# Two input projections by seven half-block products instead of eight

### What is the reference?

```python
# even layer: h (256 x 1024) @ w_in (1024 x 3072)
q, k, v, dq, dk, dv = split(h @ ev_w_in)      # then rotary, two attentions, @ w_out
# odd layer: h (256 x 1024) @ w_in (1024 x 2608)
q, kc, vc, ks, vs, kw, vw, gates = split(h @ od_w_in)   # then rotary, three attentions, @ w_out
```

### What was edited?

Each tile's product is split into token halves, halves of the 1024 input rows and halves of the 512 columns. It is formed by seven products of half blocks (four matmuls of 128x256 each) in place of eight. VectorE forms the sums of weight blocks (three 128x1024 operations before a tile, one within) and of input blocks (four 128x512 operations at the start of each stage). Three products accumulate on one bank, and ScalarE copies the bank after each of them (`seen`); VectorE adds the copies to the other products. The block sums of the second layer's compressed keys move behind the fourth product of the last tile.

```diff
+        def fast_out(name, j, place, turned_groups):      # ScalarE
+            m, bank = FAST[name] + j, B[j % 2][:, 0:256]
+            for k in range(3):
+                if k == 2:
+                    turned_groups(BETWEEN[name].get((j, 0), ()))
+                products_done(act, m, 2 * k + 1)
+                if k == 0 and j:
+                    act.wait_ge(s["proj_dve"], PROJ_DVE[PROJ[name] + j - 1])
+                a.copy(seen[k], bank).then_inc(s["fast_seen"], 1)
+            tile_ready(act, tile_of(name, j))
+            dst, twice = place(j, 1, 0)
+            a.copy(dst, spread(bank, twice)).then_inc(s["proj_act"], 1)
+            turned_groups(BETWEEN[name].get((j, 1), ()))
...
+        def weight_sums(name, j):                         # VectorE
+            m, n = FAST[name] + j, tile_of(name, j)
+            (b11, b12), (b21, b22) = weight_halves(n)
+            dve.wait_ge(landed[slot_of(n)], LANDED[n])
+            if j:
+                products_done(dve, m - 1, 4)
+            v.tensor_tensor(col_sums[0], b12, b11, ALU.subtract).then_inc(s["col_sum"], 1)
+            dve.wait_ge(s["col_sum"], 4 * m + 1)
+            v.tensor_tensor(col_sums[1], b22, col_sums[0], ALU.subtract).then_inc(s["col_sum"], 1)
+            v.tensor_tensor(b12, b22, b12, ALU.subtract).then_inc(s["col_sum"], 1)
+        def row_sums_made(name):
+            k0 = 4 * (FAST[name] > 0)
+            a11, a12, a21, a22 = (hT[:, 4 * k:4 * k + 4, P * tt:P * (tt + 1)] for tt in range(TT) for k in range(2))
+            v.tensor_tensor(row_sums[0], a21, a22, ALU.add).then_inc(s["row_sum"], 1)
+            dve.wait_ge(s["row_sum"], k0 + 1)
+            v.tensor_tensor(row_sums[1], row_sums[0], a11, ALU.subtract).then_inc(s["row_sum"], 1)
+            v.tensor_tensor(row_sums[2], a11, a21, ALU.subtract).then_inc(s["row_sum"], 1)
+            dve.wait_ge(s["row_sum"], k0 + 2)
+            v.tensor_tensor(row_sums[3], a12, row_sums[1], ALU.subtract).then_inc(s["row_sum"], 1)
+        def fast_begin(name, turned):
+            stage_transposed(dve, turned)
+            trans_evacuated(dve, TRANS[turned])
+            trans_evacuated(dve, TRANS[turned] + 1)
+            weight_sums(name, 0)
+            row_sums_made(name)
+        def fast_out(name, j, place, turned_groups, beside=None):
+            m, n = FAST[name] + j, tile_of(name, j)
+            products, extra = B[2][:, 0:256], B[3][:, 0:256]
+            def put(tt, h, first, second):
+                dst, twice = place(j, tt, h)
+                return v.tensor_tensor(dst, spread(first, twice), spread(second, twice), ALU.add)
+            dve.wait_ge(s["fast_seen"], 3 * m + 1)
+            products_done(dve, m, 2)
+            put(0, 0, seen[0], products).then_inc(s["fast_corner"], 1)
+            b21 = weight_halves(n)[1][0]
+            v.tensor_tensor(b21, b21, col_sums[1], ALU.subtract).then_inc(s["col_sum"], 1)
+            dve.wait_ge(s["fast_seen"], 3 * m + 2)
+            products_done(dve, m, 4)
+            step(v.tensor_tensor(seen[1], seen[1], extra, ALU.add))
+            turned_groups(BETWEEN[name].get((j, 0), ()))
+            if beside is not None:
+                beside()
+            if j + 1 < FAST_TILES[name]:
+                weight_sums(name, j + 1)
+            dve.wait_ge(s["fast_seen"], 3 * m + 3)
+            put(1, 1, seen[2], extra)
+            products_done(dve, m, 6)
+            put(0, 1, seen[1], products).then_inc(s["proj_dve"], 1)
+            turned_groups(BETWEEN[name].get((j, 1), ()))
...
+            for j in range(FAST_TILES[name]):             # TensorE, fast_project
+                m, n, pm = FAST[name] + j, tile_of(name, j), PROJ[name] + j
+                landed_tile(n)
+                (b11, b12), (b21, b22) = weight_halves(n)
+                if j >= 2:
+                    pe.wait_ge(s["proj_act"], PROJ_ACT[pm - 2])
+                if j == 0:
+                    trans_evacuated(pe, TRANS[turned])
+                product(B[j % 2], a11, b11).then_inc(s["fast_product"], 1)
+                if j == 0:
+                    trans_evacuated(pe, TRANS[turned] + 1)
+                else:
+                    pe.wait_ge(s["proj_dve"], PROJ_DVE[pm - 1])
+                product(B[2], a12, b21).then_inc(s["fast_product"], 1)
+                pe.wait_ge(s["row_sum"], k0 + 2)
+                pe.wait_ge(s["col_sum"], 4 * m + 2)
+                pe.wait_ge(s["fast_seen"], 3 * m + 1)
+                product(B[j % 2], s2, t2, True).then_inc(s["fast_product"], 1)
+                product(B[3], s1, t1).then_inc(s["fast_product"], 1)
+                for g in BETWEEN[name].get((j, 0), ()):
+                    between(g)
+                pe.wait_ge(s["row_sum"], k0 + 3)
+                pe.wait_ge(s["col_sum"], 4 * m + 3)
+                pe.wait_ge(s["fast_seen"], 3 * m + 2)
+                product(B[j % 2], s3, b12, True).then_inc(s["fast_product"], 1)
+                pe.wait_ge(s["row_sum"], k0 + 4)
+                pe.wait_ge(s["fast_corner"], m + 1)
+                product(B[2], s4, b22).then_inc(s["fast_product"], 1)
+                pe.wait_ge(s["col_sum"], 4 * m + 4)
+                pe.wait_ge(s["fast_seen"], 3 * m + 3)
+                product(B[j % 2], a22, b21, True).then_inc(tile_used, 1)
+                for g in BETWEEN[name].get((j, 1), ()):
+                    between(g)
...
-        project("evin", 6, hT, turned="h0", between=qk_group)
+        fast_project("evin", "h0", qk_group)
...
-        project("odin", 5, hT, turned="h2", between=qkv_group)
+        fast_project("odin", "h2", qkv_group)
```

More of the change, by code:

```diff
@@ L121 @@
         PROJ_DVE.append((PROJ_DVE[-1] if PROJ_DVE else 0) + _d)
+FAST = {"evin": 0, "odin": 6}
+FAST_TILES = {"evin": 6, "odin": 5}
 QKV_STEP = [1 + (C * _u + C - 1) // 6 for _u in range(6)]
@@ L328, in emit @@
                "odin": {(2, 0): (0, 1), (2, 1): (2, 3), (3, 0): (4, 5), (3, 1): (6, 7)}}
-    def groups_in(name, j):
-        at = BETWEEN[name]
-        return at.get((j - 1, 1), ()) + at.get((j, 0), ())
     def mod_chunk_steps(name, t):
@@ L359, in mod_group_step, with products_done, weight_halves @@
         return None
+    def products_done(eng, m, count):
+        eng.wait_ge(s["fast_product"], 6 * m + count)
+    def weight_halves(n):
+        w = ring[slot_of(n)][:].rearrange("p (c n) -> p c n", n=512)
+        return [[w[:, 4 * k:4 * k + 4, 256 * h:256 * (h + 1)] for h in range(2)] for k in range(2)]
     QKV_COL = (0, 512, 3072)
@@ L531, in emit, with even_place, odd_place, spread @@
         A_parts_flat[:, 3 * D + 512:4 * D]]
+    row_sums = [A_flat[:, 4480 + 512 * k:4992 + 512 * k].rearrange("p (c t) -> p c t", t=P) for k in range(2)] + [
+        OT_flat[:, 1280:1792].rearrange("p (c t) -> p c t", t=P),
+        A_flat[:, 5504:6016].rearrange("p (c t) -> p c t", t=P)]
+    col_sums = [gate[:].rearrange("p (c n) -> p c n", n=256) for gate in (gate1, gate2)]
+    seen = [tmp_flat[:, 256 * k:256 * (k + 1)] for k in range(3)]
+    def even_place(j, tt, h):
+        return pb[:, tt, 512 * j + 256 * h:512 * j + 256 * (h + 1)], False
+    def odd_place(j, tt, h):
+        if j < 2:
+            return even_place(j, tt, h)
+        if h and j > 2:
+            return pb[:, tt, 3072 + 256 * (j - 3):3328 + 256 * (j - 3)], False
+        c0 = 1536 if h else {2: 1024, 3: 2048, 4: 2560}[j]
+        return pb[:, tt, c0:c0 + 512].rearrange("p (g e d) -> p g e d", g=4, e=2), True
+    def spread(src, twice):
+        return bc(src.rearrange("p (g d) -> p g d", g=4), 2, [P, 4, 2, HD]) if twice else src
     hid_all = A[:, 0:4, :]
@@ L550, in emit @@
     satt = A[:, 8:16, :].rearrange("p (a c) t -> p a (c t)", a=TT)
[L552 to L560, removed]
     def evacuate_p(eng, it, k, copy, done):
@@ L954, in proj_out @@
             op(j, B[2 * (m % 2)], B[2 * (m % 2) + 1]).then_inc(s["proj_act"], 1)
-        def to_pb(j, b0, b1):
-            return a.copy(pb[:, 0, 512 * j:512 * (j + 1)], b0[:])
+        def fast_out(name, j, place, turned_groups):
[11 more added lines that the diff above has]
+            turned_groups(BETWEEN[name].get((j, 1), ()))
         def attention(name):
@@ L1138, in _ @@
         for j in range(6):
-            trans_out("qk0", to_A, groups=groups_in("evin", j))
-            proj_out("evin", j, to_pb)
+            fast_out("evin", j, even_place, lambda groups: trans_out("qk0", to_A, groups=groups))
             small_group(j)
-        trans_out("qk0", to_A, groups=(6, 7))
         act.wait_ge(s["lam_sums"], 1)
@@ L1163, in _ @@
         trans_out("h2", modulated(1, 0))
[L1165 to L1168, removed]
         for j in range(5):
-            trans_out("qkv1", to_A, groups=groups_in("odin", j))
-            proj_out("odin", j, odd_out)
+            fast_out("odin", j, odd_place, lambda groups: trans_out("qkv1", to_A, groups=groups))
         act.wait_ge(s["tail_ready"], 1)
-        m = PROJ["odin"] + 5
-        a.activation(gts[:, 0, :], B[2 * (m % 2)][:, 0:48], ACT.Sigmoid)
```

(43 more changed lines are left out.)

### Where does the old version spend its time?

One profiled execution on the slowest core, in us unless ns is written; L12 is line 12 of the kernel. 1 busy time (PEld: TensorE's weight loads), 2 busy tenths in 40 slices (PEclk: granted clock), 3 DMA queues, 4 the chain that ended last, 5 costly groups with the idle time before them and its releaser, 6 DMA issues.

```text
span 1321.8 us, 17890 instructions
## 1 busy us (share of the span) xinstructions
PE 1222.3 (92%) x7488; PEld 645.3 (49%) x7488; DVE 430.5 (33%) x1128; ACT 265.5 (20%) x622; POOL 114.9 (9%) x202
## 2 busy tenths in 40 slices
PE   4999998999899899899996999999999699999996
PEld 4445745434445565554345855555444443332333
DVE  1112643203303674421144742431122640201133
ACT  0102511112101454211121221112320211120110
POOL 1010001000011000100001000000000222222221
PEclk8999999999899899999997999999999699999998
DMA  9956968999953665499996432293335479999994
GB/s 354 376 172 199 387 220 310 387 386 387 343 179 127 231 223 186 146 386 387 387 387 247 176 127 87 106 359 139 109 125 186 168 312 409 396 385 399 387 387 153
DMA packets 173802, 357.42 MB, mean 270 GB/s; under 512 B 15845, under 2 KB 20502, under 8 KB 173718
## 3 DMA queue, kind: packets, MB, share of 16 engines
q1 hardware_dynamic: 159904, 352.33, 72.6%
q10 hardware_dynamic: 13814, 3.87, 1.3%
HBM read 355.14 MB, written 1.05 MB: 269 GB/s over the span
## 4 chain that ended last, share of the span: by engine, by line
PE 84%; DVE 5%; DMA 5%; ACT 3%; issue 2%; SPq 1%; POOL 0%; DVEq 0%; ACTq 0%
PE bank L2202 19%; PE bank L2420 9%; PE bank L2646 9%; PE bank L2469 4%; PE bank L2943 4%; PE bank L2295 4%; PE bank L2220 4%; DMA ring<-in_w_down 3%; PE bank L3003 3%; PE bank L2390 3%; PE bank L2722 2%; PE bank L2489 2%; PE bank L2287 2%; PE bank L2312 1%; DMA ring<-in_ada_w 1%
## 5 line engine op out<-in xcount | busy, mean ns | idle before, releaser
L2202 PE MATMUL bank<-ring,hT 128*128 128x512 f32 x384 | 169.0, 599 | 2.6 <-ACT hT L940 2.4
L2202 PEld LDWEIGHTS bank<-ring,hT 128*128 128x128 f32 x384 | 72.9, 192 | 90.9 <-issue 90.9
L2646 PE MATMUL bank<-ring,A 128*64 128x512 f32 x512 | 115.2, 597 | 1.7 <-DVE pb L1800 1.7
L2420 PE MATMUL bank<-ring,A 128*64 128x512 f32 x512 | 116.0, 598 | 0.0
L2202 PE MATMUL bank<-ring,OT 128*128 128x512 f32 x224 | 97.2, 593 | 1.3 <-ACT OT L1263 0.8
L2220 PE MATMUL bank<-ring,cact 128*32 128x128 f32 x2304 | 80.8, 293 | 10.6 <-DMA ring<-in_ada_w 7.6
L779 POOL TENSOR_TENSOR rstd<-rstd,nhalf 128x1 f32<-128x1 f32 x20 | 15.7, 788 | 795.3 <-DVE rstd L1332 795.3
L2220 PEld LDWEIGHTS bank<-ring,cact 128*32 128x32 f32 x2304 | 66.7, 118 | 24.4 <-issue 17.0
L2646 PEld LDWEIGHTS bank<-ring,A 128*64 128x64 f32 x512 | 34.8, 136 | 71.7 <-issue 70.8
L2202 PEld LDWEIGHTS bank<-ring,OT 128*128 128x128 f32 x224 | 42.2, 190 | 53.5 <-issue 52.5
L2420 PEld LDWEIGHTS bank<-ring,A 128*64 128x64 f32 x512 | 34.2, 136 | 65.3 <-issue 64.2
(11 more groups left out here) (492 smaller groups left out, 1681.2 us busy)
## 6 DMA issues: line engine op xcount, KB each, us to landing
ring<-in_ada_w SPq DMA_DIRECT2D x24, 2048.0 KB, 9.6
ring<-in_moe_w_gate SPq DMA_DIRECT2D x32, 1024.0 KB, 11.9
ring<-in_moe_w_up SPq DMA_DIRECT2D x32, 1024.0 KB, 14.2
ring<-in_moe_w_down SPq DMA_DIRECT2D x16, 2048.0 KB, 19.6
ring<-in_w_gate SPq DMA_DIRECT2D x16, 2048.0 KB, 11.3
ring<-in_w_up SPq DMA_DIRECT2D x16, 2048.0 KB, 10.9
ring<-in_w_down SPq DMA_DIRECT2D x16, 2048.0 KB, 19.9
ring<-in_w_in SPq DMA_DIRECT2D x13, 2048.0 KB, 19.6
```

The costliest lines, as they stand in the source:

```text
L2202: ins = mm(B[2 * (m % 2) + tt][:], lhs[:, c, tt * P:(tt + 1) * P], w[:, c, :], start=c == 0, stop=c == C - 1)
L2420: ins = mm(B[b][64 * odd:64 * (odd + 1), :], wide_h[c][:, slot:slot + 64], w[:, 2 * pair + odd, :, r, :], start=c == 0, stop=c == C - 1)
L2646: ins = mm(B[b][64 * odd:64 * (odd + 1), :], wide_h[c][:, slot:slot + 64], w[:, 2 * pair + odd, r, :], start=c == 0, stop=c == C - 1)
```

### What were the times without the change?

| | |
|---|---|
| median of three runs | 1326.24 us (1324.71 to 1333.8) |
| profiled execution | 1324.17 us, span 1321.8 us |
| TensorE matmuls (PE) | 1222.3 us busy, 92% of the span |
| TensorE weight loads (PEld) | 645.3 us, 49% |
| VectorE (DVE) | 430.5 us, 33% |
| ScalarE (ACT) | 265.5 us, 20% |
| GpSimd (POOL) | 114.9 us, 9% |

### Did it help?

Run time went up by 1.5%.

The changed kernel took 1348.05 us (median of 4 runs, 1343.88 to 1353.79) beside 1327.89 us for the kernel before (4 runs): a ratio of 1.0151, interval [1.0114, 1.0188]. It is slower by about 20 us, where 1318.5 us, some 8 us faster, had been forecast. The profiled execution, at 1353.79 us, is the longest of the four; its span is 1351.7 us, and matmuls take 1230.3 us of it (91%).

What follows compares the result with a forecast made beforehand. TensorE was taken to bound both projection stages. 1326.2 us less 16.8 for eleven tiles, plus 6.6 for stage starts, 1 for late block sums and 1.5 for clock, gave about 1318.5 us, range 1311.5 to 1324.5.

Steps and rivals of the forecast that it cites:

- The step that failed: Inside each stage: VectorE's added sums, some 6.6 us a tile beside 12.2 us of TensorE, stay hidden.
- The gain per tile: Both projections: a tile falls from 13.74 to 12.2 us; eleven tiles give back about 16.8 us.
- the danger that the prediction named: VectorE's sums, stretched by GpSimd, cost 2.5 us in each of eleven tiles: about 1346 us; slower by over 1%: 0.06.
- The start of a stage: Third product waits for VectorE's first sums, about 5 us against 3.5 of two products: 3.3 us idle TensorE, twice.
- The end of the second layer: Block sums, eight of 1.02 us, begin behind the last tile's fourth product and hold up its outputs by about 1 us.
- lower clock of every kind: TensorE after idle stretches, such as before the second stage: slower clock may cost 1.5 us.

### Why was the prediction wrong?

**The main cause.** ScalarE issues 25 small loads of parameters between the tiles of the first projection. Before, the tile's banks were copied once in 13.7 us and the issue, at most 9.4 us for one tile's group (95.23 to 104.60), was over before the next tile's copy. The change makes TensorE wait for a ScalarE copy three times a tile, and the first of these copies is wanted only one product (1.7 us) behind the product that it copies. In ScalarE's program the loads stand ahead of that copy, so TensorE stood still until they were issued: 18.7 us in five waits, and about 11 us more because the records behind a wait ran slowly (five times 16 records in 29.2 us in all, where five times 3.62 is 18.1). With the loads issued by SyncE and nothing else changed, the first projection took 78.1 us in place of 108.8 and the kernel 1317.89 us in place of 1348.05, which is 0.9922 [0.9893, 0.9951] of the kernel before. The same move in the kernel before changed nothing (0.9995 [0.9969, 1.0021]).

**The step that failed.** The prediction added up VectorE's new work for a tile and found that "the last of it ends about 1 us before the next tile's second product wants it. So it stays hidden inside a stage." For VectorE this held: with the loads on SyncE TensorE waited for VectorE only at the start of each stage and at the end of the second. But the sum has no term for ScalarE. Its three copies a tile were taken as there on time, a cost of nothing without a reason, and they cost 18.7 us of standing and about 11 us of lower clock. Both the line that issues the loads and the time that they hold ScalarE were to be had before: the call `small_group(j)` stands directly behind the changed line of ScalarE's loop (in the kernel; the diff above doesn't show it), and in ScalarE's timeline of the kernel before one 2 KB load took 5.29 us to issue. ScalarE was listed as busy for a fifth of the span and looked free; issuing isn't counted as busy.

**The gain per tile** was right. A tile without transposes between its products took 12.09 us in place of 13.74, with 12.2 forecast. VectorE's four large sums took 1.22 us each, as estimated, also beside GpSimd's rotary work; the danger that the prediction named, sums stretched until TensorE waits in every tile, didn't come.

**The start of a stage** was overrated. TensorE waited 0.9 us (first layer) and 1.8 us (second) for the first sums, where 3.3 us twice had been counted. The first 16 records took 5.38 and 4.93 us in place of the 3.5 counted, and so covered more of VectorE's work. With the loads on SyncE the second layer's first 16 records took 3.62 us, and the wait was 3.05 us, near the forecast.

**The end of the second layer** was right in the wait and too small in what comes with it. The block sums held TensorE for 0.7 us, with 1 forecast, but the stretch up to the attention lost 5.9 us, the rest at a lower clock: its last 64 matmul records took 7.01 us in place of 4.46, at a granted clock of 0.50 in place of 0.77. For lower clock of every kind 1.5 us had been counted. With half of the sums ahead of the last tile's outputs and the loads on SyncE the stretch took 23.2 us (22.9 before the change), and the kernel 1312.24 us, 0.9894 [0.9852, 0.9936]. With seven products in the second layer alone the same wait of 0.66 us was there and the stretch lost only 1.5 us, so how much clock the wait costs stays open.

**The sum.** First layer +22.0, second layer -5.4 and +5.9, together +22.5 us by the traces, against about 20 measured between the medians. The two traced executions themselves differ by more, 29.9 us in span (1351.7 and 1321.8). Of the rest, 3.8 us lie between the two projections (226.8 us in place of 223.0), with a granted clock of 0.80 in 25 us of it (220.58 to 245.58) where it was 1.00 before. This isn't the first layer's loss: with seven products in the second layer alone, and the first layer as before, this stretch took 226.3 us with the same 0.80. Another 3.3 us lie behind the start of the second layer's attention. What takes these 7.1 us is not shown.

With the loads on SyncE the three stretches give -8.7, -3.9 and +4.4, or -8.2, against -8.1 between the medians. That this is so near the -7.7 that had been forecast is in part luck: the two projections gained 12.6 where 10.2 had been counted (16.8 less two starts of 3.3), and the end lost 4.4 where at most 2.5 had been counted, 1 for the wait and 1.5 for lower clock.

**How the issue holds an engine.** ScalarE's next copy began at 60.04, when the last of four loads had been issued (from 59.29, for 0.65 us). The Trainium skill says, under "Perfetto Trace Analysis", section "DMA Instruction — HWDGE (DVE, Sync)", that the sequencer which issues a transfer is free for its next instruction only when all descriptors have been generated. The trace agrees, with the end of the last issue at 59.94 and the copy at 60.04. The Trainium skill's "DMA: Bandwidth & Descriptors", section "Issuing engines are not separate DMA queues", says that issuing from several engines saves only the sequencer's time to start a transfer, which is "usually small relative to the DMA itself". The first half agrees with the move to SyncE, which gained by freeing ScalarE while the loads still held SyncE for 5.29, 5.26 and 3.44 us; the second is not borne out here, where two loads of 2 KB took 6.13 and 3.65 us to issue and 15.1 and 8.0 us from issue to landing.

### What carries over to other kernels?

When a change puts an engine's small operation between two pieces of TensorE's work, read that engine's whole instruction stream in order, with the transfers it issues, and not its busy share: here four loads that took some 8 us to issue cost nothing while ScalarE's next copy came 13 us later, and 5.1 us of standing TensorE once the copy was wanted 3.4 us behind the start of the issue (at 55.4, issue from 52.00). Then look for what else that engine's order delays at the last tile, where no next tile covers it. When the same code saves in one stage and loses in another, look first at what differs around it.

### What did the runs show of the hardware?

- A load's issue time didn't go by its size. Loads of biases of 2 KB, spread over 128 partitions, held ScalarE for 6.13 and 3.65 us in the first two tiles, while loads of 64 KB issued just before them took 0.60 and 0.67 us. Issued by SyncE, a 64 KB load took 5.26 us and one of 2 KB behind it 3.44 us. What a long issue waits for is not shown; a busy DMA alone doesn't explain it, since the changed kernel's first two loads took 0.46 and 0.60 us at a busy share of the DMA engines of 1.09, as the profile counts it, and the third 6.13 us at 1.07.
- The granted clock after a wait, in the changed kernel's first layer (columns: the stretch, its length, busy time of PE, PEld, DVE, ACT and POOL, clock, DMA share, GB/s):

```profile
49.90:55.40 5.50, 5.50 (x26) 4.52 (x24) 1.72 (x3) 0.37 (x1) 2.38 (x5) 1.00 1.05 386
60.50:66.10 5.60, 5.54 (x17) 4.61 (x18) 1.50 (x2) 0.37 (x1) 0.00 (x0) 0.65 1.12 351
66.10:74.90 8.80, 8.71 (x41) 7.32 (x39) 4.67 (x6) 0.74 (x2) 2.37 (x5) 1.00 0.46 131
```

  TensorE ran at the full 2.4 GHz up to the wait of 5.14 us; behind it the clock was 0.65 of that on average, which lies between its two levels, 1.2 and 2.4 GHz, and full again from 66.1. The length of a wait alone didn't tell what it costs: behind 2.01 us the next 16 records took 5.38 us (changed kernel, last tile of the first layer), behind 2.11 us 3.72 us (start of the second layer, with the loads on SyncE and half of the block sums earlier). Before the first of these waits the clock was 1.00, before the second 0.78.
